# Mixer attention: values stationary, probabilities moving, two heads in one pass of columns, and the softmax division moved ahead of the transposes

## What was changed

In `values1` the values of a head (64 columns) become the stationary operand and its transposed probabilities move (256 columns for the first tile of keys, 128 for the second). Two heads are done together: one writes rows 0 to 63 of the PSUM bank and the other rows 64 to 127, in alternating instructions. The output is thus born transposed, so `turn_attention` (8 transposes of TensorE in all) and its semaphores go; ScalarE and VectorE split it directly from PSUM (`outputs_hi`, `attn_lo`). The division can then no longer follow the product: VectorE takes the reciprocal of each head's sums and multiplies that head's probabilities in SBUF (`scaled`), and the transposes wait for this instead of for the exponential. `four_heads` goes. VectorE now runs two heads per turn of its loop: it does the bias and maximum of both before it scales the first.

```diff
--- before.py
+++ after.py
@@ -161,7 +161,6 @@
         idle = XN[:, 1, 0:P]
 
         qkn = XN[:, :, :].rearrange("p t (n c) -> p n t c", n=2)
-        attn1 = XN[:, :, 0:BANK]
         sq = view(work, 0, 2048, "p (n t c) -> p n t c", n=2, t=NT)
         q1t = view(work, 0, 1024, "p (k s) -> p k s", k=4)
         k1t = view(work, 1024, 1024, "p (k s) -> p k s", k=4)
@@ -248,7 +247,8 @@
 
         s_psum, neg_ready, exp_done, pt_psum, pt_ready, pv_psum = (
             [sem(f"{n}_{i}") for i in range(3)] for n in ("s_psum", "neg_ready", "exp_done", "pt_psum", "pt_ready", "pv_psum"))
-        rinv_ready, a_done = [sem(f"rinv_ready_{i}") for i in range(3)], [sem(f"a_done_{i}") for i in range(3)]
+        rinv_ready, a_done = [sem(f"rinv_ready_{i}") for i in range(3)], [None] + [sem(f"a_done_{i}") for i in (1, 2)]
+        probs_scaled = sem("probs_scaled")
         at_psum, at_hi, at_lo = sem("at_psum"), sem("at_hi"), sem("at_lo")
         y_psum_t, y_hi, y_lo = sem("y_psum_t"), sem("y_hi"), sem("y_lo")
 
@@ -566,7 +566,7 @@
             def turn_probs(i, h, bank):
 
                 src = [probs1, probs2, probs3][i]
-                pe.wait_ge(exp_done[i], 2 * h + 2)
+                pe.wait_ge(exp_done[i] if i else probs_scaled, 2 * h + 2)
                 for b in range(3):
                     m = pe.transpose(ps[:, bank, b * P:(b + 1) * P], src[:, h % 2, b * P:(b + 1) * P], ident)
                 m.then_inc(pt_psum[i], 1)
@@ -627,17 +627,16 @@
                 pe.matmul(o[1], pt[:, h % 2, P:2 * P], v[:, 0, h * n:(h + 1) * n], start=True, stop=False)
                 pe.matmul(o[1], pt[:, h % 2, 2 * P:3 * P], v[:, 1, h * n:(h + 1) * n], start=False, stop=True).then_inc(pv_psum[i], 1)
 
-            def values1(h):
-                values(0, h, v1, h // 4, [(h % 4) * DH1, S + (h % 4) * DH1], DH1)
-
-            def turn_attention(p):
-
-                pe.wait_ge(a_done[0], 2 * p + 2)
-                for k in (2 * p, 2 * p + 1):
-                    for t in range(NT):
-                        col = (k % 2) * S + t * P
-                        m = pe.transpose(ps[:, p, col:col + P], attn1[:, t, k * P:(k + 1) * P], ident)
-                m.then_inc(at_psum, 1)
+            def values1(pair):
+
+                pe.wait_ge(pt_ready[0], 2 * pair + 2)
+                heads = [(slice(DH1 * i, DH1 * (i + 1)), i, slice(DH1 * (2 * pair + i), DH1 * (2 * pair + i + 1))) for i in range(2)]
+                col = pair % 2 * S
+                for rows, i, d in heads:
+                    pe.matmul(ps[rows, pair // 2, col:col + S], v1[:, 0, d], pt1[:, i, 0:S], start=True, stop=False)
+                for rows, i, d in heads:
+                    m = pe.matmul(ps[rows, pair // 2, col + P:col + S], v1[:, 1, d], pt1[:, i, S:S + P], start=False, stop=True)
+                m.then_inc(pv_psum[0], 1)
 
             u_step(0)
             scores1(0)
@@ -647,8 +646,6 @@
                         scores1((h + 1) // 2)
                     u_step(h + 1)
                 else:
-                    values1(h - 1)
-
                     pe.wait_ge(par_landed, 16)
                     pe.wait_ge(u_ready, 2)
                     for g in range(4):
@@ -657,13 +654,11 @@
                         m = pe.matmul(o[:, P:S], u_sb[:, 1, g * P:(g + 1) * P], band[:, g, S:S + P], start=False, stop=True)
                         if g % 2:
                             m.then_inc(d_psum, 1)
+                if h >= 2 and h % 2 == 0:
+                    values1(h // 2 - 1)
                 if h >= 2:
                     pe.wait_ge(pt_ready[0], h - 1)
                 turn_probs(0, h, 6 + h % 2)
-                if 1 <= h < H1 - 1:
-                    values1(h - 1)
-                if h == H1 - 2:
-                    turn_attention(0)
             def attention_out(nb, p):
 
                 wh, wl = take(C_WOUT + nb)
@@ -682,14 +677,13 @@
             pe.wait_ge(at_lo, 1)
             pe.wait_ge(neg_ready[0], 2 * H1)
             attention_out(0, 0)
-            values1(H1 - 1)
+            values1(H1 // 2 - 1)
 
             for g in range(4):
                 pe.wait_ge(d_act if g // 2 else d_dve, 1)
                 m = pe.matmul(ps[:, 2 + g // 2, (g % 2) * S:(g % 2) * S + S], pool_w[:, g, :], d_t[:, g, :], start=True, stop=True)
                 if g % 2:
                     m.then_inc(y_psum, 1)
-            turn_attention(1)
             attention_out(1, 0)
             pe.wait_ge(at_lo, 2)
             attention_out(0, 1)
@@ -1092,8 +1086,13 @@
 
             def attn_hi(n, banks, k0, h=xth):
                 for j, b in enumerate(banks):
-                    act.wait_ge(at_psum, n + j + 1)
+                    act.wait_ge(at_psum, n + j - 1)
                     act.activation(h[:, k0 + 2 * j:k0 + 2 * j + 2, :], ps[:, b, :].rearrange("p (k s) -> p k s", k=2), ACT.Copy).then_inc(at_hi, 1)
+
+            def outputs_hi(half):
+
+                act.wait_ge(pv_psum[0], 2 * half + 2)
+                act.activation(a1h[:, 2 * half:2 * half + 2, :], ps[:, half, :].rearrange("p (k s) -> p k s", k=2), ACT.Copy).then_inc(at_hi, 1)
 
             def part_high(c, cols, part):
 
@@ -1149,7 +1148,7 @@
                     act.wait_ge(chunk_used, C_WIN + 8)
                     for t in range(NT):
                         act.activation(u_sb[:, t, :], ps[:, 2 + t, :], ACT.Copy, scale=rstd[:, t:t + 1]).then_inc(u_ready, 1)
-            attn_hi(0, [0], 0, a1h)
+            outputs_hi(0)
             act.wait_ge(d_psum, 2)
             act.activation(d_t[:, 2:4, :].rearrange("p g s -> p (g s)"), ps[:, 3, :], ACT.Copy).then_inc(d_act, 1)
             hi(C_WIN + 7 + RING)
@@ -1157,7 +1156,7 @@
                 act.wait_ge(y_psum, g // 2 + 1)
                 act.activation(xth[:, 4 + g, :], ps[:, 2 + g // 2, (g % 2) * S:(g % 2) * S + S], ACT.Copy,
                                scale=sm[:, SM_PS + g:SM_PS + g + 1]).then_inc(p_hi, 1)
-            attn_hi(1, [1], 2, a1h)
+            outputs_hi(1)
             hi(C_WOUT + RING)
             hi(C_WOUT + 1 + RING)
             hi(C_WOUT + 2 + RING)
@@ -1515,7 +1514,7 @@
                 buf = [pt1, pt2, pt3][i]
                 dve.wait_ge(pt_psum[i], h + 1)
                 if h >= 2:
-                    dve.wait_ge(pv_psum[i], h - 1)
+                    dve.wait_ge(pv_psum[i], h - 1 if i else h // 2)
                 dve.tensor_copy(buf[:, h % 2, :], ps[:, bank, 0:SPAN]).then_inc(pt_ready[i], 1)
 
             def attn_lo(n, banks, k0, hi=xth, rest=xtl):
@@ -1574,28 +1573,30 @@
                 dve.tensor_scalar(q1t[:, 2 * b:2 * b + 2, :].rearrange("p k s -> p (k s)"), ps[:, b, :], sm[:, SM_GQ:SM_GQ + 1], SCALE1, ALU.mult, ALU.mult).then_inc(q1_ready, 1)
             dve.wait_ge(par_landed, 16)
 
-            def four_heads(p):
-
-                heads = slice(4 * p, 4 * p + 4)
-                dve.wait_ge(exp_done[0], 8 * p + 8)
-                dve.reciprocal(rinv[:, heads, :], sums[:, heads, :]).then_inc(rinv_ready[0], 1)
-                dve.wait_ge(rinv_ready[0], p + 1)
-                dve.wait_ge(pv_psum[0], 4 * p + 4)
-                for t in range(NT):
-                    dve.tensor_tensor(attn1[:, t, p * S:(p + 1) * S].rearrange("p (h d) -> p h d", h=4), ps[:, p, t * S:(t + 1) * S].rearrange("p (h d) -> p h d", h=4),
-                                      rinv[:, heads, t].unsqueeze(2).broadcast_to([P, 4, DH1]), ALU.mult).then_inc(a_done[0], 1)
-
-            for h in range(H1):
-                masked(0, h, lambda t: bias1[:, h, P:2 * P] if t == 0 else bias1[:, h, :], 4)
-                if h >= 1:
+            def scaled(h):
+
+                dve.wait_ge(exp_done[0], 2 * h + 2)
+                dve.reciprocal(rinv[:, h, :], sums[:, h, :]).then_inc(rinv_ready[0], 1)
+                dve.wait_ge(rinv_ready[0], h + 1)
+                for t in range(NT):
+                    p = probs1[:, h % 2, COL[t]:COL[t] + KEYS[t]]
+                    dve.tensor_scalar(p, p, rinv[:, h, t:t + 1], None, ALU.mult).then_inc(probs_scaled, 1)
+
+            def bias_of(h):
+                return lambda t: bias1[:, h, P:2 * P] if t == 0 else bias1[:, h, :]
+
+            for h in range(0, H1, 2):
+                masked(0, h, bias_of(h), 4)
+                if h:
                     probs_out(0, h - 1, 6 + (h - 1) % 2)
-                if h == 5:
-                    four_heads(0)
+                masked(0, h + 1, bias_of(h + 1), 4)
+                scaled(h)
+                scaled(h + 1)
+                probs_out(0, h, 6 + h % 2)
             attn_lo(0, [0], 0, a1h, a1l)
             dve.wait_ge(d_psum, 1)
             dve.tensor_copy(d_t[:, 0:2, :].rearrange("p g s -> p (g s)"), ps[:, 2, :]).then_inc(d_dve, 1)
             probs_out(0, H1 - 1, 6 + (H1 - 1) % 2)
-            four_heads(1)
             for g in range(4):
                 dve.wait_ge(p_hi, 2 * (g // 2) + 2)
```

## The program it belongs to

```python
def chunked_attention(q, k, v, q_gain, k_gain, rel_bias):
    q = rmsnorm(q.reshape(B, S, N_HEADS, HEAD_DIM), q_gain)      # S 256, N_HEADS 8, HEAD_DIM 64
    k = rmsnorm(k.reshape(B, S, N_HEADS, HEAD_DIM), k_gain)
    v = v.reshape(B, S, N_HEADS, HEAD_DIM)
    ...
        s = jnp.einsum('bqhd,bkhd->bhqk', qb, kb).astype(jnp.float32) * scale + bias
        s = jnp.where(valid[None, None], s, NEG_INF)
        p = jax.nn.softmax(s, axis=-1)
        return jnp.einsum('bhqk,bkhd->bqhd', p.astype(vb.dtype), vb)
...
def hybrid_mixer(h, w_in, q_gain, k_gain, rel_bias, pool_w, pool_scale, w_out):
    proj = h @ w_in
    ...
    a = chunked_attention(q, k, v, q_gain, k_gain, rel_bias)
    p = multiscale_pool(u, pool_w, pool_scale)
    return jnp.concatenate([a, p], axis=-1) @ w_out
```

## The kernel as it stood

| | us |
|---|---|
| median of 3 runs | 725.88 |
| lowest, highest | 725.26, 725.99 |
| the profiled execution | 725.27 |
| its span in the trace | 723.5 |

### Profiler output for the unedited kernel

The page is one execution under the profiler, slowest core; times in us unless marked ns, Lnnn a source line. Parts: engine busy times, 40 slices in busy tenths (PEclk is TensorE's granted clock), DMA queues, the critical chain, the costliest instruction groups (busy, mean ns, idle before and its releaser), DMA issues.

```text
span 723.5 us, 9778 instructions
## 1 busy us (share of the span) xinstructions
PE 710.0 (98%) x3764; PEld 599.7 (83%) x3764; DVE 477.7 (66%) x723; ACT 374.9 (52%) x507; POOL 62.1 (9%) x34
## 2 busy tenths in 40 slices
PE   8999999999999999999999999999999999999996
PEld 7888888888887888888888888888888988876884
DVE  5796777755476446777667755486771737897756
ACT  6854555444277545744455545377434624576351
POOL 0000000000001320000000000000007342140001
PEclk9999999999999999999999999999999999999999
DMA  8996554555355343654455565454655314543001
GB/s 301 368 342 239 191 202 184 175 190 216 118 195 212 118 165 131 255 204 175 174 188 203 190 227 210 147 186 164 226 181 198 118 63 138 175 149 117 2 0 59
DMA packets 20676, 128.32 MB, mean 177 GB/s; under 512 B 2432, under 2 KB 3328, under 8 KB 6432
## 3 DMA queue, kind: packets, MB, share of 16 engines
q1 hardware_dynamic: 20160, 127.41, 48.8%
q10 hardware_dynamic: 432, 0.29, 0.1%
q0 software_dynamic: 48, 0.13, 0.1%
HBM read 126.77 MB, written 1.05 MB: 177 GB/s over the span
## 4 chain that ended last, share of the span: by engine, by line
PE 94%; DMA 1%; DVE 1%; SPq 1%; ACT 1%; issue 0%; DVEq 0%
PE ps L382 22%; PE ps L371 16%; PE ps L373 15%; PE ps L372 15%; PE ps L383 11%; PE ps L381 3%; PE ps L380 2%; DMA raw<-in_gu 1%; PE ps L571 1%; PE ps L913 1%; PE ps L392 1%; PE ps L627 1%; PE ps L628 1%; PE ps L626 1%; SPq L306 1%; PE ps L741 1%
## 5 line engine op out<-in xcount | busy, mean ns | idle before, releaser
L382 PE MATMUL ps<-xt,whi 128*128 128x512 f32 x728 | 261.6, 398 | 2.0 <-DVE wlo L1533 2.0
L383 PE MATMUL ps<-xt,wlo 128*128 128x256 f32 x728 | 204.2, 281 | 0.0
L1388 DVE TENSOR_TENSOR wlo<-raw,whi 128x2048 fp32r<-128x2048 f32 x68 | 156.7, 2314 | 41.0 <-ACT whi L988 40.7
L988 ACT ACTIVATE whi<-raw 128x2048 fp32r<-128x2048 f32 x78 | 148.6, 1908 | 50.1 <-PE ps L373 48.2
L382 PEld LDWEIGHTS ps<-xt,whi 128*128 128x128 f32 x728 | 137.0, 188 | 31.6 <-DVE xt L1401 2.2
L383 PEld LDWEIGHTS ps<-xt,wlo 128*128 128x128 f32 x728 | 137.5, 189 | 4.3
L371 PE MATMUL ps<-whi,xt 128*128 128x512 f32 (+1 forms) x304 | 121.3, 399 | 0.9 <-issue 0.8
L373 PE MATMUL ps<-whi,xt 128*128 128x512 f32 (+1 forms) x304 | 117.0, 385 | 0.0
L372 PE MATMUL ps<-wlo,xt 128*128 128x512 f32 (+1 forms) x304 | 116.7, 384 | 0.0
L1341 POOL TENSOR_TENSOR wlo<-raw,whi 128x2048 fp32r<-128x2048 f32 (+1 forms) x10 | 45.5, 4548 | 556.5 <-ACT whi L988 556.5
L1032 ACT ACTIVATE work<-ps 128x512 f32<-128x512 f32 x44 | 26.1, 597 | 102.1 <-PE ps L381 101.8
(11 more groups left out here) (215 smaller groups left out, 760.5 us busy)
## 6 DMA issues: line engine op xcount, KB each, us to landing
raw<-in_gu SPq DMA_DIRECT2D x41, 1024.0 KB, 4.8
raw<-in_dn SPq DMA_DIRECT2D x22, 1024.0 KB, 4.7
raw<-in_win SPq DMA_DIRECT2D x8, 1024.0 KB, 4.8
raw<-in_fqk SPq DMA_DIRECT2D x8, 1024.0 KB, 4.8
raw<-in_wout SPq DMA_DIRECT2D x4, 1024.0 KB, 5.0
raw<-in_fg SPq DMA_DIRECT2D x4, 1024.0 KB, 4.8
raw<-in_fv SPq DMA_DIRECT2D x4, 1024.0 KB, 4.7
raw<-in_fo SPq DMA_DIRECT2D x4, 1024.0 KB, 4.8
```

Of the source, the lines that this page charges most:

```text
L382: pe.matmul(ps[:, bank, :], wh, x, start=first, stop=False)
L383: return pe.matmul(*small, start=False, stop=False)
L988: act.activation(whi[:, c % RING, 0:n], raw[:, c % RING, 0:n], ACT.Copy).then_inc(hi_ready, 1)
L1388: dve.tensor_tensor(wlo[:, c % RING, 0:n], raw[:, c % RING, 0:n], whi[:, c % RING, 0:n].bitcast(F32), ALU.subtract).then_inc(lo_ready, 1)
```

## Measured

Slower: a run takes 0.74% more time than it did.

The changed kernel takes 730.99 us (median of 4 runs, 730.20 to 732.53) against 725.63 for the kernel before; the ratio is 1.0074 with a 95% interval of 1.0062 to 1.0087. The change made the kernel slower by 5.4 us. Its profiled execution took 730.20 us, with a span of 728.4.

The account below looks back on a forecast made before the run. The prediction took TensorE to bound the stretch: 1.8 us shed and 1.15 us of waits added, net about -0.7, gave 725.2 us, with an 8 in 10 range of 723.9 to 726.7.

Parts of the forecast that it names:

- What bounds the stretch: From 230 to 268 us TensorE's products bound throughout; the first head's only wait for another engine is 0.37 us.
- TensorE's saving: Output transposes removed save 0.88 us; four pairs of values products sharing columns save about 0.9; together 1.8 us.
- the strongest way that the prediction saw to the slow side: Values products' column halves do not overlap, a pair costs 1.3: 727.6 us with longer waits, 726.2 without; slower had chance 0.11.
- The wait at the first head: VectorE's reciprocal and multiplications before the first head's transposes add about 0.65 us in full, as TensorE already waits there.
- Nothing in the middle heads: At the middle heads no wait is added, since TensorE has a step of u and the values product meanwhile.
- The waits at the end: Band products may wait 0.15 us for u_sb; the outputs' first rest, behind the last head's scaling and a copy, adds 0.35.

## Review

### Why the prediction was wrong: a term that collided with an engine it never looked at

The forecast was 725.2 us, in a range up to 726.7 and with a chance of 0.11 for slower; measured were 730.99 against 725.63 before, a ratio of 1.0074.

**The main cause.** The changed kernel multiplies each head's probabilities by a reciprocal on VectorE, SBUF to SBUF. At the first and the fifth head (of 8) this falls into a weight subtraction of GpSimd of 4.5 us, and the multiplication ends only when GpSimd has ended: 3.75 us for a pair that takes 0.55 alone, and 2.01 the second time. The transposes wait for it, and TensorE bounds this stretch. Behind 3.92 us of idle time its clock was granted at half speed, and the products of the next step of u took 0.43 us each and not 0.23. With the multiplication in a form that does not wait for GpSimd, and all else of the change in place, the kernel took 724.83 us, 0.87 under the kernel before (95% interval 0.1 to 1.5). So the collision accounts for the whole loss of 5.4 us and hides a gain of about 0.9.

The Trainium skill describes this on the page "SBUF — State Buffer", section "Who interferes with whom": VectorE and GpSimd share one pair of ports, held for a whole instruction; `tensor_scalar` can enter a mode that takes both pairs, except in the form that also writes out its accumulator. The traces agree: the plain form stood still (3.75 us), the form with a sum did not (0.35 and 0.47 us), and neither did a copy from PSUM (0.56 us). They show which form stands still; a port is not seen in them.

**What bounds the stretch: right.** The prediction took it to be TensorE. TensorE was on the chain throughout before, so each wait added to it came out in the time almost in full.

**TensorE's saving: right.** The prediction had 0.88 us for the output transposes that go, and 0.9 for four pairs of values products if two heads share the columns as the scores share the rows, 1.8 together. Here are the chains of waits of the kernel whose multiplication has the form with a sum, and of the kernel before (L571 a head's transposes, L617 the first scores, L371 a product of u or of the output):

```profile
231.33 0.91 PE ps L617 x8
...
237.69 0.33 PE ps L571 x3
...
243.14 0.33 PE ps L571 x3
...
260.44 0.23 PE ps L371
```

```profile
242.61 0.33 PE ps L571 x3
...
261.39 0.23 PE ps L371
```

From the second head's transposes to the fourth's it is 5.45 us (237.69 to 243.14) against 5.78 before (236.83 to 242.61), 0.33 less a pair. From the first scores to the output product behind the pooling branch it is 29.11 (231.33 to 260.44) against 29.93 (231.46 to 261.39), 0.82 less. The waits in it are longer by 0.92 at the first head and 0.17 ahead of the pooling branch's products; so TensorE sheds 1.9, of which the transposes are 0.88 and the four pairs about 1.0. A pair of values products took 0.58 + 0.22 = 0.80 us where two heads took 2 x 0.61, and the transposes behind it took 0.48 and not 0.33. So the strongest way that the prediction saw to the slow side, two halves that do not overlap and cost 1.3 a pair, did not come about. (Its sum for that way without longer waits comes to 726.5 by its own terms and not 726.2, which changes nothing.)

**The wait at the first head: this is the step that failed.** It was put at 0.65 us, from the duration of a copy of as many columns. That copy reads PSUM, and it took 0.56 us beside GpSimd as well; the multiplication reads SBUF. Without GpSimd the figure would have done: counted from the first scores, the transposes began 0.7 us later than before with GpSimd held back and the plain form, and 0.9 later with the form that does not wait. In the changed kernel they began 3.9 us later. The prediction looked at how long VectorE and TensorE take and not at what GpSimd did from 232.9 to 237.5, although the same instruction was in the trace of before.

**"Nothing in the middle heads": wrong in the changed kernel, right without the collision.** The prediction expected no wait there, since TensorE has other products to do. TensorE waited 1.22 us for the fifth head; with the other form no middle head waited.

**The clock: not in the prediction.** It had no term for it. With 16 products put into the idle time of the changed kernel the granted clock stayed at 1.00, and the time fell by 1.66 us. The section "HAM oscillation — how this bites in real kernels" of the Trainium skill's page "TensorE: Matmul & The Clock Gate" warns of idle gaps between products; the trace agrees, with a granted clock of 0.50 from 239.1 to 242.3 us behind the gap.

**The waits at the end: smaller than thought.** The prediction added 0.15 us for the wait of the pooling branch's band products for their input `u_sb`; that came out as 0.17 in the changed kernel. The 0.35 it added for the first rest of the outputs did not appear.

The sum by the chains of waits, changed kernel against the one whose multiplication does not collide:

| term | us |
|---|---|
| start of the first head's transposes (237.78 against 234.70, starts of the stretch aligned by 0.1) | 3.0 |
| first to second head's transposes, clock (4.26 against 2.99) | 1.3 |
| second to third, still the clock (2.80 against 2.53) | 0.3 |
| third to fourth (2.92 in both) | 0.0 |
| wait at the fifth head (3.74 against 2.52, from the transposes before it) | 1.2 |
| together | 5.8 |
| the spans, 728.4 against 722.5 | 5.9 |

Two other ways around the collision point the same way. With GpSimd's subtractions held back the kernel took 725.14 us, and with the multiplication on ScalarE 725.68; neither differs from the kernel before (725.52 beside them) beyond the noise. And the kernel before, with nothing but one head's probabilities multiplied by 1.0 on VectorE, took 731.53: two instructions of 0.55 us together, put inside GpSimd's, cost 6.0 us, about as much as the whole change.

### What to carry to other kernels

Before an instruction is put on VectorE, see what GpSimd does at that moment. A plain multiplication within SBUF can stand still until a GpSimd instruction ends, and the wait shows as a long duration and not as idle time, so look for one instruction whose largest duration is far above its median (here 3.48 us against 0.35). If the engine that waits for it is TensorE, add what its clock loses: behind a gap of 3.92 us that was 1.6 us here, behind one of 1.22 us nothing (granted clock 1.00). Once the collision was out of the way, the swap of stationary and moving operand with two heads in the columns was worth 1.9 us of TensorE, of which the earlier division gave back about 1.

### What the hardware showed that was not expected

- A pair of multiplications of 128 and 256 columns took 0.55 us in the plain form, 3.75 and 2.01 where it met GpSimd. In the form with a sum the two took 0.35 and 0.47 us each time, 0.77 together: slower alone, and unaffected beside GpSimd.
- One idle gap of 3.92 us on TensorE led to a granted clock of 0.50. In the changed kernel it cost some 1.6 us; in the kernel before with the multiplication added, the first two heads' transposes lay 5.34 us apart (238.08 to 243.42) against 2.92, so 2.4 us for the same gap. There the clock was at 0.50 from 238 us on, in the changed kernel only from 239.1; why is open.
- Two heads' values products with 64 stationary columns each, in alternating instructions, overlapped: 0.80 us for 2 x 384 moving columns, where 384 columns on the full array took 0.65 (256 columns 0.43, 128 columns 0.22).
